# Regrouping the attention scores of a two-layer mixing block over the PSUM banks

**Trace summary.** The page is one execution under the profiler, slowest core; times in us unless marked ns, Lnnn a source line. Parts: engine busy times, 40 slices in busy tenths (PEclk is TensorE's granted clock), DMA queues, the critical chain, the costliest instruction groups (busy, mean ns, idle before and its releaser), DMA issues.

```text
span 938.7 us, 20423 instructions
## 1 busy us (share of the span) xinstructions
PE 916.4 (98%) x8848; PEld 869.5 (93%) x8848; DVE 680.7 (73%) x972; ACT 555.8 (59%) x851; POOL 7.6 (1%) x12
## 2 busy tenths in 40 slices
PE   8899999999999999999999999999999999999996
PEld 7788799999999999878999999999989899989896
DVE  6899667866664589976777666448799679588675
ACT  6873566654443588355754544338587667585665
POOL 0010000000000001000000000000000000000000
PEclk9999999999999999999999999999999999999998
DMA  8342115665554544211466655554544335444231
GB/s 324 151 174 95 48 56 188 214 261 183 201 201 180 180 163 151 98 64 46 140 251 232 250 192 182 204 197 135 179 136 138 132 135 180 147 168 157 93 135 67
DMA packets 24169, 150.94 MB, mean 161 GB/s; under 512 B 2960, under 2 KB 3472, under 8 KB 7056
## 3 DMA queue, kind: packets, MB, share of 16 engines
q1 hardware_dynamic: 24080, 149.64, 44.7%
HBM read 147.26 MB, written 1.05 MB: 158 GB/s over the span
## 4 chain that ended last, share of the span: by engine, by line
PE 67%; DVE 20%; ACT 7%; issue 3%; SPq 1%; DMA 1%; DVEq 0%; ACTq 0%
PE bank L1914 9%; PE bank L1912 8%; PE bank L1913 8%; DVE w_lo L277 6%; PE bank L2145 4%; PE bank L1936 3%; PE bank L1934 3%; PE bank L1935 3%; PE bank L2146 3%; PE bank L2147 3%; ACT w_hi L271 2%; PE bank L1075 1%; PE bank L2177 1%; PE bank L589 1%; PE bank L1165 1%
## 5 line engine op out<-in xcount | busy, mean ns | idle before, releaser
L277 DVE TENSOR_TENSOR w_lo<-w_raw,w_hi 128x1024 fp32r<-128x1024 f32 x256 | 306.0, 1224 | 106.2 <-ACT w_hi L271 105.5
L271 ACT ACTIVATE w_hi<-w_raw 128x1024 fp32r<-128x1024 f32 x256 | 259.4, 1054 | 206.3 <-PE bank L1914 104.9
L1912 PE MATMUL bank<-act_hi,w_hi 128*128 128x256 f32 x704 | 194.5, 276 | 0.0
L1913 PE MATMUL bank<-act_lo,w_hi 128*128 128x256 f32 x704 | 194.3, 276 | 0.0
L1914 PE MATMUL bank<-act_hi,w_lo 128*128 128x256 f32 x704 | 194.3, 276 | 0.0
L1912 PEld LDWEIGHTS bank<-act_hi,w_hi 128*128 128x128 f32 x704 | 132.2, 188 | 0.1
L1913 PEld LDWEIGHTS bank<-act_lo,w_hi 128*128 128x128 f32 x704 | 132.2, 188 | 0.0
L1914 PEld LDWEIGHTS bank<-act_hi,w_lo 128*128 128x128 f32 x704 | 132.2, 188 | 0.0
L2145 PE MATMUL bank<-act_hi,w_hi 128*128 128x256 f32 x352 | 100.2, 285 | 0.3
L2147 PE MATMUL bank<-act_hi,w_lo 128*128 128x256 f32 x352 | 97.7, 278 | 0.0
L2146 PE MATMUL bank<-act_lo,w_hi 128*128 128x256 f32 x352 | 97.7, 278 | 0.0
(11 more groups left out here) (367 smaller groups left out, 1982.1 us busy)
## 6 DMA issues: line engine op xcount, KB each, us to landing
w_raw<-in_w_ffn SPq DMA_DIRECT2D x66, 1024.0 KB, 4.8
w_raw<-in_w_mix SPq DMA_DIRECT2D x62, 1024.0 KB, 4.9
small_w<-in_small SPq DMA_DIRECT2D x2, 1280.0 KB, 7.6
w_raw<-in_w_mix SPq DMA_DIRECT2D x8, 256.0 KB, 6.3
x_res<-in_x_channels SPq DMA_DIRECT2D x4, 256.0 KB, 6.1
probs<-in_w_mix SPq DMA_DIRECT2D x2, 512.0 KB, 7.5
probsT<-in_w_mix SPq DMA_DIRECT2D x1, 1024.0 KB, 10.1
mem<-in_mem_channels SPq DMA_DIRECT2D x1, 1024.0 KB, 7.2
```

Of the source, the lines that this page charges most:

```text
L271: self.nc.scalar.activation(hi, self.piece(self.raw_slot(g), p), ACT.Copy).then_inc(self.hi_ready, 1)
L277: self.nc.vector.tensor_tensor(lo, self.piece(self.raw_slot(g), p), hi.bitcast(fp32), ALU.subtract).then_inc(self.lo_ready, 1)
L1912: TE.matmul(o, hi[:, w], HI[:, k, :], start=(k == 0 and x == 0), stop=False)
L1913: TE.matmul(o, hi[:, w], LO[:, k, :], start=False, stop=False)
```

**Timings so far.**

| what | value |
| --- | --- |
| time, median of 3 runs | 940.28 us (938.91 to 940.81) |
| span of the profiled execution | 938.7 us |
| TensorE matmuls (PE) busy | 916.4 us, 98% |
| TensorE weight loads (PEld) busy | 869.5 us, 93% |
| VectorE (DVE) busy | 680.7 us, 73% |
| ScalarE (ACT) busy | 555.8 us, 59% |
| chain that ended last, by engine | PE 67%, DVE 20%, ACT 7%, issue 3% |
| in 690 to 700 us: PE, DVE, ACT busy | 10.00, 9.79, 7.73 us |

**Task.**

```python
def stick_breaking_attention(q, k, v):            # 6 heads of 64
    ...
        z = jnp.einsum('bhqd,bhkd->bhqk', qb, kb, preferred_element_type=jnp.float32) * scale
        past = jnp.arange(q1)[None, :] < jnp.arange(q0, q1)[:, None]
        log_beta = jax.nn.log_sigmoid(z)
        log_one_minus = jnp.where(past, log_beta - z, 0.0)
        later = lax.cumsum(log_one_minus, axis=3, reverse=True) - log_one_minus
        w = jnp.where(past, jnp.exp(log_beta + later), 0.0)
        outs.append(jnp.einsum('bhqk,bhkd->bhqd', w.astype(v.dtype), vb))

def second_block(x, mem, norm_g, w_in, mem_norm_g, w_mem_kv, w_out, final_norm_g):
    for layer in range(DEPTH):                    # DEPTH = 2
        h = rms_norm_2(x, norm_g[layer])
        proj = jnp.einsum('btd,dc->btc', h, w_in[layer])
        sb_q, sb_k, sb_v, sb_g, mb_q, mb_k, mb_v, mb_g, mem_q, mem_g = jnp.split(proj, split_at, axis=-1)
        o_sb = stick_breaking_attention(...)      # 6 heads
        q_mb = partial_rotary(split_heads(mb_q, MOBA_HEADS), pos)
        k_mb = partial_rotary(split_heads(mb_k, MOBA_HEADS), pos)
        o_mb = moba_attention(...)                # 6 heads; one block of keys, so causal softmax
        m = rms_norm_2(mem, mem_norm_g[layer])
        mkv = jnp.einsum('bmd,dc->bmc', m, w_mem_kv[layer])
        o_mem = memory_attention(...)             # 4 heads
        mixed = jnp.concatenate([o_sb, o_mb, o_mem], axis=-1)   # each times silu of its gate
        x = x + jnp.einsum('btc,cd->btd', mixed, w_out[layer])
```

**Change tried.** All six stick-breaking heads' scores are computed in one stretch after chunk 3, each head in a bank of its own (0 to 5), in pairs with the two 256-column products first and the two 128-column ones behind them, and with one signal for each pair. `stick_abs` and `stick_masked` read the new banks; their places in the order of ScalarE and VectorE stay. The three rotary products follow one another. The two parts of the first softmax group's scores follow one another ahead of chunk 10. The memory row goes to bank 5 and its wait moves to the second `stick_sums`. Waits that protect the banks move accordingly.

```diff
@@ -2186,25 +2186,29 @@
     def mem_spread(pe):
         pe.wait_ge(*at("roped", 1))
         pe.wait_ge(*at("mem_rs_diag", NT))
-        TE.matmul(banks[0][:, 0:T], cst("ones"), DG, start=True,
+        pe.wait_ge(*at("sb_zm", 6))
+        TE.matmul(banks[5][:, 0:T], cst("ones"), DG, start=True,
                   stop=True).then_inc(*up("inner_sums"))
 
-    def stick_scores(pe, h):
-        if h == 0:
-            projected(pe, 2)
-        if h >= 2:
-            pe.wait_ge(*at("sb_abs", h - 1))
-            pe.wait_ge(*at("sb_zm", h - 1))
-        q, k = PJ[rows(h), S_SBQ + h // 2, :], PJ[rows(h), S_SBK + h // 2, :]
-        o = banks[4 + h % 2]
-        TE.matmul(o[:, 0:T], k[:, 0:P], q, start=True, stop=True)
-        TE.matmul(o[:, T:384], k[:, P:T], q[:, P:T], start=True, stop=True).then_inc(*up("sb_s"))
+    def stick_scores(pe):
+
+        projected(pe, 2)
+        q = lambda h: PJ[rows(h), S_SBQ + h // 2, :]
+        k = lambda h: PJ[rows(h), S_SBK + h // 2, :]
+        for i in range(3):
+            for h in (2 * i, 2 * i + 1):
+                TE.matmul(banks[h][:, 0:T], k(h)[:, 0:P], q(h), start=True, stop=True)
+            for h in (2 * i, 2 * i + 1):
+                last = TE.matmul(banks[h][:, T:384], k(h)[:, P:T], q(h)[:, P:T], start=True, stop=True)
+            last.then_inc(*up("sb_s"))
 
     def stick_sums(pe, h):
         pe.wait_ge(*at("sb_lom", 1 + h // 3))
         if h < 2:
             pe.wait_ge(*at("sb_abs", 6))
             pe.wait_ge(*at("sb_zm", 6))
+            if h == 1 and layer == 0:
+                pe.wait_ge(*at("inner_norm", 1))
         else:
             pe.wait_ge(*at("sb_arg", h - 1))
         o = banks[4 + h % 2]
@@ -2226,13 +2230,13 @@
     SB_SCALE = HD ** -0.5
 
     def stick_abs(act, h):
-        act.wait_ge(*at("sb_s", h + 1))
-        S.activation(LL[:, h, :], banks[4 + h % 2][:, 0:384], ACT.Abs, scale=SB_SCALE,
+        act.wait_ge(*at("sb_s", h // 2 + 1))
+        S.activation(LL[:, h, :], banks[h][:, 0:384], ACT.Abs, scale=SB_SCALE,
                      bias=cst("zero")).then_inc(*up("sb_abs"))
 
     def stick_masked(dve, ch, h):
         dve.wait_ge(*at("sb_abs", h + 1))
-        ch.post(V.scalar_tensor_tensor(ZS[:, h, :], banks[4 + h % 2][:, 0:384], SB_SCALE, cst("sbbias"),
+        ch.post(V.scalar_tensor_tensor(ZS[:, h, :], banks[h][:, 0:384], SB_SCALE, cst("sbbias"),
                                        ALU.mult, ALU.add), "sb_zm")
 
     def stick_exp(act, x):
@@ -2270,8 +2274,7 @@
         base, kt, _ = GROUPS[g]
         if g == 0 and t == 0:
             pe.wait_ge(*at("roped", 3))
-        if g == 0 and t == 1 and layer == 0:
-            pe.wait_ge(*at("inner_norm", 1))
+            pe.wait_ge(*at("sb_zm", 4))
         if g == 1 and t == 0:
             pe.wait_ge(*at("probs_T_sb", 4))
         if g == 1 and t == 1:
@@ -2328,8 +2331,7 @@
 
     def turn(pe, i):
         projected(pe, Q_MB + i)
-        if i == 0:
-            norm.wait_rs(pe)
+        pe.wait_ge(*at("sb_zm", i + 1))
         TE.matmul(banks[i][:, :], cst("rotb"), PJ[:, S_MBQ + 2 * i:S_MBQ + 2 * i + 2, :],
                   start=True, stop=True).then_inc(*up("turned"))
 
@@ -2418,7 +2420,7 @@
 
     def mem_row(dve, ch):
         dve.wait_ge(*at("inner_sums", 1))
-        ch(V.tensor_copy(MRS[:, :], banks[0][:, 0:T]), "inner_norm")
+        ch(V.tensor_copy(MRS[:, :], banks[5][:, 0:T]), "inner_norm")
 
     def evacuate(dve, q):
         st.used(dve, q + 1)
@@ -2445,29 +2447,21 @@
             norm.scaled_spread(pe, banks[1])
         proj(pe, 2)
         proj(pe, 3)
-        stick_scores(pe, 0)
-        proj(pe, 4, (0,))
-        stick_scores(pe, 1)
-        proj(pe, 4, (1, 2, 3))
-        stick_scores(pe, 2)
-        stick_scores(pe, 3)
+        stick_scores(pe)
+        proj(pe, 4)
         proj(pe, 5)
         proj(pe, 6)
         pe.wait_ge(sem("second_in"), 16)
-        turn(pe, 0)
-        stick_scores(pe, 4)
-        turn(pe, 1)
-        turn(pe, 2)
-        stick_scores(pe, 5)
+        for i in range(3):
+            turn(pe, i)
         proj(pe, 7)
         proj(pe, 8)
         proj(pe, 9)
         if layer == 0:
             mem_spread(pe)
         soft_scores(pe, 0, 0)
-        proj(pe, 10, (0, 1))
         soft_scores(pe, 0, 1)
-        proj(pe, 10, (2, 3))
+        proj(pe, 10)
         stick_sums(pe, 0)
         stick_sums(pe, 1)
         proj(pe, 11)
```

**Outcome.** Run time stayed within half a per cent, down by 0.31%.

The changed kernel takes 937.18 us (median of 6 runs, 936.76 to 937.93) where the kernel before takes 940.16 us (6 runs, 938.91 to 940.81). The ratio is 0.9969 with a 95% interval of 0.9958 to 0.9980: faster by 2.9 us, 1.9 to 3.9 us. The forecast was 937.3 us.

A forecast was written before the change was run, and what follows sets the result against it. The ScalarE and VectorE chain to chunk 9's low part bounds TensorE: 1.1 us kept there plus 0.4 us behind it is 1.5 us a layer, 3.0 us in both, from 940.28 to 937.3 us; range 934.9 to 939.6 us.

The forecast's parts named there:

- TensorE's saving was 2.5 us a layer up to chunk 7: Stick-breaking heads' scores in one stretch after chunk 3: 2.35 instead of 4.8 us a layer, 2.5 us less on TensorE.
- Most of it does not reach the end: At chunk 9's low part: TensorE, 2.5 us earlier, waits for the ScalarE and VectorE chain and keeps 1.1 us.
- Its distance there: First stick-breaking score to chunk 6's rounding after the change: 2.15 + 5.65 us, so a start at 674.7 instead of 675.80.
- without a gap: VectorE, from the rounding of chunk 6 up to chunk 9: claimed to have no idle gap.
- How much TensorE was early at chunk 9: At the wait for chunk 9's low part: TensorE was to arrive 2.5 us earlier in each layer.
- Joining the softmax scores: First softmax group's scores, behind chunk 9: one leaving and return less, 0.4 us a layer.
- The way to be slower: Late weight chunks or ScalarE and VectorE colliding: chunks 5 to 11 lose 1 us a layer net, 942.3 us; slower: 0.05.

The follow-up runs named there:

- the full stretch: Changed kernel with the products of all three stick-breaking pairs after chunk 3 taken head by head (wide, narrow, wide, narrow); 937.30 us, ratio 0.9969.

**Why the prediction was right.**

**The main cause.** The changed kernel is 2.9 us faster (1.9 to 3.9 by the interval) because in each of two layers it gains about 1.4 us up to the first `stick_sums`: 0.97 us in front of weight chunk 9 and 0.43 us behind it. (`stick_sums` is the attention product behind chunk 10. Each chunk of weights is rounded to a high part by ScalarE and given a low part by VectorE before TensorE can finish with it.) In front of chunk 9 what counted was one wait on ScalarE. Its fixed order has the `stick_abs` of head 2 ahead of the rounding of chunk 6. Before, the score of head 2 came only after chunk 4, so that the rounding began 1.36 us after TensorE was through with chunk 4; after the change that score is early, and the rounding begins 0.08 us after it. TensorE itself is through with chunk 4 0.3 us later than before, as all six heads now stand ahead of it. Together the rounding of chunk 6 starts 7.9 instead of 8.9 us after the first score, and the chain through ScalarE and VectorE that starts there delivers chunk 9 that much earlier. Behind chunk 9 the two parts of the softmax scores share one leaving of the chunks and one return to them. No run moved only that `stick_abs` behind the rounding in the kernel before, so how much of the 0.97 us this alone would bring is open.

**TensorE's saving was 2.5 us a layer up to chunk 7: the work fits, a new wait took some of it.** The forecast had 0.8 us for the heads ahead of chunk 5 and 1.7 us at the three rotary products behind chunk 6. In the trace TensorE reaches the rotary products 18.53 us after the first score instead of 19.32 (0.79 us less), and the products with all that stood between them take 2.74 instead of 4.56 us (1.82 us less). That makes 2.6 us. But the low part of chunk 7 was not there: a wait of 0.49 us, where the forecast named chunk 9 alone.

**Most of it does not reach the end: right, and the step that carried the forecast.** The forecast held that TensorE, early by 2.5 us, would wait for chunk 9 and keep 1.1 us of it. It kept 0.97 us. The chain from the high part of chunk 6 to the last low part of chunk 9 is 28.02 us in layer 1 of the kernel before and 28.03 us in the changed one, and it was 28.03 or 28.04 us in four variants that left VectorE's order alone, whatever TensorE had to do in between. What set the time was where that chain starts: 8.9 us after the first score before, 7.9 after. The forecast had both reasons right: the scores of heads 2 and 3 as its start before, the use of chunk 4 after; the `stick_abs` through which the scores held the rounding it did not name. Its distance there was 0.1 us short, 7.80 instead of 7.91 us, because the time from the return to chunk 4 to the rounding was 5.75 us where it had 5.65. Not all of VectorE's work there was without a gap, as the forecast had it: ahead of its first softplus VectorE was idle for 0.63 us before and 0.44 us after, while ScalarE's logarithm was still running; the chain's length did not change by it. That chunks 4 to 6 ran as closely after the change as before, at 113.4 ns from matmul to matmul, the forecast took for granted, and this was luck: with the products of each pair taken head by head, layer 0 had 117.8 ns there and the rounding started at 8.21 us. With VectorE's second softplus moved behind chunk 9's low part, at no change of work, layer 1 gained another 1.02 us: that was the time that TensorE had been made to wait there.

The Trainium skill, "Perfetto Trace Analysis", section "Identifying the Most-Contended Engine", says that the busy share of matmuls is a poor measure of how near TensorE is to its limit. Here the share told nothing of the change either: it was 98% before and after, while the wait for chunk 9 went from 0.33 to 1.05 us, though a wait of this size, 0.1% of the span, is too small to show in it.

**How much TensorE was early at chunk 9: mis-sized.** The forecast took 2.5 us less work to mean an arrival 2.5 us earlier. The wait there grew by 0.7 us only (1.05 - 0.33), and 0.97 us came through, so TensorE arrived about 1.7 us earlier. Of the other 0.9 us, 0.49 went in the wait for chunk 7. The rest went into the matmuls themselves: in chunks 7 and 8 they followed one another at 117.8 ns instead of 113.3, over 96 matmuls 0.4 us. This changed nothing in the end, as TensorE had to wait at chunk 9 anyway.

**Joining the softmax scores, 0.4 us a layer: right.** The forecast had 0.4 us for one leaving and return less. From the return to chunk 9 to the first `stick_sums` it is 10.26 instead of 10.68 us in layer 1, and 10.68 instead of 11.11 us in layer 0. With the two parts put apart again the kernel took 937.99 us, 0.8 more than the changed kernel, and in layer 1 the first `stick_sums` came 0.42 us later.

**The way to be slower did not occur.** The forecast had named late weight chunks or engines in each other's way, for 942.3 us. Either would have shown as a longer chain up to chunk 9 or as time lost behind it. The chain is as long as before, and nothing of the 1.4 us is given back up to the next layer: from the first score of layer 0 to that of layer 1 it is 141.28 instead of 142.78 us.

**What the experiments' expectations missed.** With heads 4 and 5 taken out of the stretch and put ahead of the rotary products, chunk 4 was used earlier and the kernel took 936.68 us; 1.3 us less than the changed kernel had been expected and 0.5 came. The matmuls of chunks 4 to 6 went at 117.8 ns there, so that the chain started 0.47 us earlier and not 0.65, and in layer 0 TensorE then waited 0.3 us for the softmax of the first group. With each pair's products also taken head by head, the matmuls went at 113.4 ns and the kernel took 936.12 us, 1.1 us less; that the order of the products caused this is not shown, as in the full stretch it did not. With the second softplus moved behind chunk 9's low part, 2.1 us less had been expected and 1.0 came (936.22 us), since in layer 0 TensorE then waited 0.7 us for the same softmax. The times of these variants lie 0.5 to 1.1 us apart with intervals of about 1 us either way; in the profiled executions, from the first score to the end, the second takes 1.1 us and the third 1.4 us less than the changed kernel and the first nothing less, so that a gain of the first is not shown.

**What to carry to other kernels.**

When a change saves time on the busiest engine, follow the chain of waits from the place of the saving to the next data that this engine needs from the others: what comes through is what moves the start of that chain, and the rest turns into a wait. Look also at what stands ahead of that start in the other engines' fixed order: here one `stick_abs` whose input came late held the rounding of a whole chunk for over 1 us. Then the place of a piece of work can count more than its size; here the scores of two heads were free, up to chunk 9, in front of the rotary products and cost about 0.5 us a layer in front of chunk 4. A reordering that removes a wait is worth about the wait that is there, and only until the next wait: moving VectorE's second softplus behind chunk 9's low part gave 1.02 us in the second layer after the change and 0.44 us before it, but in the first layer the softmax of the next group took most or all of it back.

**What the runs showed of the hardware.**

**Two distances between matmuls.** A row of split-precision matmuls (128x256, each with its own weight load) goes in the chunks looked at either at about 113.4 or at 117.8 ns from one start to the next. In chunks 4 to 9 one of the two held until the row was interrupted by a product of another kind or a wait, and then either could follow. With each pair's wide products first, it was 113.4 ns in chunks 4 to 6 behind three pairs of heads and 117.8 ns behind two pairs, in both layers. With the products head by head, it was 113.4 ns in both layers behind two pairs, but 117.8 ns in layer 0 and 113.4 ns in layer 1 behind three. The same code also differs between executions: in chunk 3 of layer 0, ahead of everything that the variants change, seven profiles show 117.8 ns and one 113.3. The granted clock was 1.00 in both. At 48 matmuls a chunk the difference is 0.2 us a chunk, as much as an interruption costs. A long row at the other distance therefore moves a time by as much as some of the differences between the variants here. What chooses between the two stays open.

The Trainium skill, "TensorE: Matmul & The Clock Gate", section "Back-to-back issue gap", says that in a stream of weight loads and matmuls the spacing is set by both. The trace does not contradict it, with 188 ns for a weight load and 276 ns for a matmul that overlap the neighbouring ones; which of the two moves the spacing from 113.4 to 117.8 ns no run here shows.

**Two heads for the price of one.** Two score products of 256 columns on different halves of the rows took 0.63 us together, no more than one alone (0.63 us), and in the middle of a stretch 0.43 us. Taken head by head, wide (256 columns) and narrow (128) in turn, they still ran side by side, but the second pair took 0.53 us for its wide products. The Trainium skill, "TensorE: Matmul & The Clock Gate", section "The mechanism", says that tiles on different row groups compute at the same time; the trace agrees, with 0.63 us for one and for two.
